# A hybrid decoder layer on eight cores: new turns for the sample requests' key and value slabs, a thirteenth weight slab, earlier output products, first tokens through GpSimd's queue

**Profiler page.** How to read it: one execution, slowest core, us unless ns; L and a number is a source line. 1 busy time by engine, 2 the same in 40 slices (tenths; PEclk the granted TensorE clock), 3 DMA queues, 4 the chain that set the end, 5 groups by cost and what they waited for, 6 DMA issues and landing times.

```text
span 1893.2 us, 41234 instructions; the slowest of 8 cores (1877.8 to 1893.2 us)
## 1 busy us (share of the span) xinstructions
PE 1757.6 (93%) x14480; PEld 1127.0 (60%) x14480; DVE 919.3 (49%) x2133; ACT 944.4 (50%) x1799; POOL 220.6 (12%) x421
## 2 busy tenths in 40 slices
PE   6999999689899989999968999999999996999997
PEld 3665567455567757676736556666665673556664
DVE  3221678865622152157766641152218687755214
ACT  4322667866533342267976741252137776774122
POOL 1111121100102111011100000010101110000100
PEclk9999999899899989999989999999999998999998
DMA  9997889816989999668965635594844985433651
GB/s 188 164 158 123 137 140 168 137 28 113 187 137 160 174 182 174 108 112 128 173 115 90 148 63 91 101 189 78 146 68 84 158 149 92 90 67 58 118 91 67
DMA packets 69767, 234.56 MB, mean 124 GB/s; under 512 B 8352, under 2 KB 13088, under 8 KB 68768
## 3 DMA queue, kind: packets, MB, share of 16 engines
q0 software_dynamic: 60048, 208.23, 66.4%
q1 hardware_dynamic: 9520, 23.68, 4.1%
HBM read 428.16 MB, written 13.38 MB: 233 GB/s over the span
## 4 chain that ended last, share of the span: by engine, by line
PE 80%; DVE 7%; ACT 5%; issue 4%; DMA 4%; DVEq 0%; ACTq 0%; SPq 0%; POOL 0%; POOLq 0%
PE ps L437 50%; PE ps L490 16%; PE ps L584 4%; PE ps L551 3%; DMA ring<-wgu 2%; PE ps L458 1%; DMA ring<-vs 1%; PE ps L446 1%; PE ps L538 1%; ACT L193 1%; DVE yg_a L1051 1%; DMA TX_a<-x_in 1%; DVE yg_a L1025 1%; DVE yg_b L1025 1%; PE ps L527 1%
## 5 line engine op out<-in xcount | busy, mean ns | idle before, releaser
L437 PE MATMUL ps<-yg_a,ring 128*128 128x384 bf16 x2976 | 512.1, 327 | 7.4 <-DMA ring<-wgu 6.3
L437 PE MATMUL ps<-yg_b,ring 128*128 128x384 bf16 (+1 forms) x2976 | 455.2, 309 | 0.2 <-DVE Y_a L1128 0.2
L437 PEld LDWEIGHTS ps<-yg_a,ring 128*128 128x128 bf16 x2976 | 289.8, 98 | 198.9 <-issue 13.3
L437 PEld LDWEIGHTS ps<-yg_b,ring 128*128 128x128 bf16 x2976 | 290.8, 98 | 143.7 <-issue 1.3
L1065 DVE TENSOR_TENSOR big_b<-Cp_b,ps 128x384 bf16<-128x384 f32 (+1 forms) x132 | 67.2, 509 | 247.0 <-PE ps L437 241.3
L816 ACT ACTIVATE Cp_b<-ps 128x384 f32<-128x384 f32 (+1 forms) x132 | 60.0, 454 | 240.0 <-PE ps L437 233.8
L1065 DVE TENSOR_TENSOR big_a<-Cp_a,ps 128x384 bf16<-128x384 f32 x132 | 72.4, 553 | 216.6 <-PE ps L437 211.7
L490 PE MATMUL ps<-big_a,ring 128*128 128x384 bf16 x1056 | 176.9, 326 | 0.0
L193 ACT ACT_TABLE_LOAD x133 | 170.6, 1283 | 3.4 <-PEq L243 1.1
L816 ACT ACTIVATE Cp_a<-ps 128x384 f32<-128x384 f32 x132 | 64.2, 490 | 203.8 <-PE ps L437 197.8
L490 PE MATMUL ps<-big_b,ring 128*128 128x384 bf16 (+1 forms) x1056 | 158.5, 308 | 0.0
(11 more groups left out here) (275 smaller groups left out, 2332.9 us busy)
## 6 DMA issues: line engine op xcount, KB each, us to landing
ring<-wgu POOLq DMA_DIRECT2D x132, 512.0 KB, 10.4
ring<-wd POOLq DMA_DIRECT2D x66, 512.0 KB, 7.1
ring<-win POOLq DMA_DIRECT2D x48, 512.0 KB, 10.7
ring<-taps POOLq DMA_DIRECT2D x48, 512.0 KB, 11.9
ring<-wout POOLq DMA_DIRECT2D x24, 512.0 KB, 12.0
ring<-kTs POOLq DMA_DIRECT2D x16, 512.0 KB, 15.7
ring<-vs POOLq DMA_DIRECT2D x16, 512.0 KB, 14.5
ring<-taps POOLq DMA_DIRECT2D x24, 256.0 KB, 11.4
```

What stands on the lines that cost most here:

```text
L437: ins = pe.matmul(out, l, m, start=(k == 0), stop=(k == n - 1))
```

**Old kernel.**

- median of 3 runs: 1893.2 us (1889.99 to 2190.1)
- the profiled execution's own time: 1894.77 us
- its span, slowest core (core 3): 1893.2 us
- the 8 cores: 1877.8 to 1893.2 us
- TensorE busy: 1757.6 us (93%)
- VectorE, ScalarE, GpSimd busy: 919.3, 944.4, 220.6 us
- HBM read, over the span: 428.16 MB, 233 GB/s with the writes
- mean granted clock of the slowest core: 0.968

**Computes.**

```python
def decoder_layer(x, conv4_buf, lru_h0, conv31_buf, mem_k, mem_v, p):
    x = x + 0.5 * rmsnorm(swiglu(rmsnorm(x, ...), ff1...), ...)          # f0
    mix, ... = token_mixer(rmsnorm(x, ...), ...)                         # mx
    x = x + rmsnorm(mix, ...)
    x = x + rmsnorm(memory_attention(rmsnorm(x, ...), mem_k, mem_v, p['w_q'], p['w_o']), ...)   # at
    x = x + 0.5 * rmsnorm(swiglu(rmsnorm(x, ...), ff2...), ...)          # f1

def token_mixer(h, conv4_buf, lru_h0, conv31_buf, p):
    z_x, z_g, z_v, z_gate = jnp.split(h @ p['w_in'], ...)     # 1024 -> 4096
    xc, _ = causal_dwconv(z_x, ..., width 4)
    lru, _ = rg_lru(xc, ...)                                  # gates, scan over positions
    y_lru = jax.nn.gelu(z_g) * lru
    glu = z_v * jax.nn.sigmoid(z_gate)
    c, _ = causal_dwconv(glu, ..., width 31)
    y_conf = jax.nn.silu(layernorm(c, ...))                   # over 1024 channels
    return jnp.concatenate([y_lru, y_conf], axis=-1) @ p['w_out'], ...

def memory_attention(h, k, v, w_q, w_o):                      # 4 heads of 256, 256 memory tokens
    q = h @ w_q
    prob = jax.nn.softmax(q @ k^T / 16)
    return (prob @ v) @ w_o
# d_model 1024, d_ff 2816; prompts: k, v from mem_prompt; samples: k, v from caches, per request
```

**Change tried.** It does six things. The order of the steps on every engine (TURNS, and the PSUM banks that go with it) is new; in it the last steps of stream s, with their key and value slabs, come later, among the steps of the second pass. The ring has 13 slabs in place of 12, for which one small tile moves into another's memory. In half a the first 8 products of the output are made ahead of the layer norm's results for 4 banks in place of 2 (still 2 in half b), and they are made in two pieces, products 0 to 5 and 6 to 7, the first of which waits for channel 5 of the recurrence in place of channel 7. The first tokens of both halves are asked for by GpSimd, in the same queue as the slabs, and slabs 1 and 4 wait for them no longer. At the end of half b's last FFN, GpSimd does the last 2 of the 8 chunks of the multiplication with the norm and of the residual's addition.

```diff
-NRING = 12
+NRING = 13
...
-EARLY = 2
+EARLY = {"a": 4, "b": 2}
+CUT = 6
...
     "tensor": turns(
...
-        "2ba3b5aba3ba7b4aba4b6a3ba3b4a2b2aba3b4ab2a20ba3b3abab6ab9a3bab2a4b3a4b3a2b5a18bab2aba2b8sb16s3ba2sbs2a2sa4b3asb3s2a2s2asa5ba4ba3b2ab5a11ba"
-        "2b3ab3sa2bsb3sb3a2b4sbab2ab7absb4aba9b2ab2abs2babs2bab2ab2a2ba5b3a3b3ab6absasaba2s2b3sbsabsb3sa2sa6b5ab3ab2a3b3a13b5a8b3ab10ab2ab2a15b5a6b"
...
+        "a7ba2ba3b3ab4ab3aba2b4a4b3ab2a20b5a3b2a2b2a3bab6ab5a2bababa4b4a6b2ab6a14b12sb10sbsb3ab2a5b2as2a2sa2sbs2a2s2bsa2b2sabsba4ba4b4a4sba2ba4b2sa"
+        "4b3a2sb19sab4sab2a6b3aba7sa2baba3sa4b6a2sbasa4b3sab12sba3b3saba4b8a2b3ab5sb5a2b2ab2a4bab2sa7ba4b3ab2aba2b2a3bsa3b3a19ba2sa2b3a4b7abasb2a2b"
+        "a6sa2b2ab6a4b2a4b2a4ba6bab6aba5b3abab3ab7ab6aba3b2a2b2a6b2a6b2a2b2abab3a3b5abab7a10ba3b3a2bab11a29b5ab7abab5a3b2a3b7a2ba7bab2a2b4a9ba15b2a"
...
+            def out_early(si, g, d, k0, k1):
+                sid = g.sid
+                n = n_in(sid, si, "mx")
+                sv = slab(si, "mx", "out", d)[:, :].rearrange("p (k f) -> p k f", k=16)
+                if k0 == 0:
+                    bank(("y", si, "mx", sid, d), act_norm, "yg", si, "mx", sid, d)
+                if d == 0:
+                    pe.wait_ge(*dve_mix("ylru", si, sid, k1 - 1))
+                b = ps[bank_of["y", si, "mx", sid, d]]
+                for k in range(k0, k1):
+                    pe.matmul(b[:, :n], sv[:, k, :], g.big[:, k, :n], start=(k == 0), stop=False)
...
-                for d in range(EARLY):
-                    yield
-                    out_half(si, g, d, 0)
+                for k0, k1 in ((0, CUT), (CUT, 8)):
+                    for d in range(EARLY[sid]):
+                        yield
+                        out_early(si, g, d, k0, k1)
...
-                for d in range(9):
+                top = 6 if (si, tag, sid) == (PASSES - 1, "f1", "b") else 8
+                for d in range(top + 1):
...
+            def first_x(g):
+                sid = g.sid
+                at, n = X_BLOCK[sid, 0]
+                for q in range(4):
+                    pool.dma_start(out=flat(g.TX[:])[:, 2 * q * W:2 * (q + 1) * W], in_=x_in[:, at + 2 * q * n:at + 2 * (q + 1) * n]).then_inc(
+                        *in_x0[sid, q].up(0))
+
             for n, key in enumerate(slabs.order):
                 src = source(*key)
+                if n == 0:
+                    first_x(HA)
                 if n == 1:
-                    pool.wait_ge(*in_x["a", 3](0))
-                if n == 4:
-                    pool.wait_ge(*in_x["b", 3](0))
+                    first_x(HB)
...
+            n = n_out("b", PASSES - 1, "f1")
+            pool.wait_ge(*act_norm("yrstd", PASSES - 1, "f1", "b"))
+            for d in (6, 7):
+                pool.tensor_tensor(out=HB.yg[:, d, :n], in0=HB.yg[:, d, :n], in1=HB.rstd[:, :n], op=ALU.mult).then_inc(*pool_norm.up("ygr", PASSES - 1, "f1", "b", d))
+            for d in (6, 7):
+                pool.wait_ge(*pool_norm("ygr", PASSES - 1, "f1", "b", d))
+                pool.tensor_tensor(out=HB.x[:, d, :n], in0=HB.x[:, d, :n], in1=HB.yg[:, d, :n], op=ALU.add).then_inc(
+                    *pool_norm.up("x", PASSES - 1, "f1", "b", d))
```

More of the change, by code:

```diff
@@ L40 @@
-EARLY = 2
+    "012345012435012435012435012435012435012435012435014235014235014235014235014235014235014235014235014235014235104325140325140325140324032510"
+    "324351204351204205134254132405132401235412304123504235104235123512340513453402153402530125340125412305143205314202020202053143513541541532"
+    "041532041532041532043210254310254310254304320512403512340513254013254012350412354012354021534012540312540312540312540312540312540312540312"
+    "540312540312540312540312540312540312540312540312450124530124530215340215340215031205312054321054321054321054321054321054321054321054321054"
@@ new lines @@
+    "321054321054321054321054321405231450231450231540315240315430152403152403152405214502134502345102451403520314532354051423051423153105432054"
+    "312053125410325410324513242051342424242420513420542054205134205134205134205134521302413540213540213540213540213540354215420341520341520341"
+    "250341253041253041253041253041253041253041253041253041253041253041253041253041530415304152304513204513204513204513204513204531204531204531"
+    "204531204531204531204531204531204531204531204532104532014530214530214530214530124531240513245012345012345013205143205143251425143025120543"
@@ L44, in turns @@
+    "105241351032410325410352410524152424530145230140521413052414141414130524132143214320514320514320514320512045304512430251430251430251430251"
+    "435014203145320145320145321045321054320154320145320145320145320145320145320145320145320145320143201432051432051420514325140")
+EARLY = {"a": 4, "b": 2}
+CUT = 6
 def turns(text):
@@ L57 @@
     "tensor": turns(
-        "a8b4a3b2a2b2a5ba2b7a2b5a2bab2a5b3a4b3ma2b6m3b2mam3bma2b4ab3maba2bamb3a4ba4bab4a5b3a7m2a3bab4a5ba3b2a4ba7b2aba2ba2b4a5b12ab3ab5ab5a4b2a2b4a"
-        "2ba3b5aba3ba7b4aba4b6a3ba3b4a2b2aba3b4ab2a20ba3b3abab6ab9a3bab2a4b3a4b3a2b5a18bab2aba2b8sb16s3ba2sbs2a2sa4b3asb3s2a2s2asa5ba4ba3b2ab5a11ba"
-        "2b3ab3sa2bsb3sb3a2b4sbab2ab7absb4aba9b2ab2abs2babs2bab2ab2a2ba5b3a3b3ab6absasaba2s2b3sbsabsb3sa2sa6b5ab3ab2a3b3a13b5a8b3ab10ab2ab2a15b5a6b"
-        "ab3a2ba7b3ab4a2bab2a2b2a3b3a4ba7ba2b2aba2b4a5b10aba3b8a4ba2ba2b6a3ba2b2a3b10a2b2a6b5a2ba6b7a4b5a2b3aba21b2a4b3ab13a8b8a3b2a2ba11baba6ba5b2"
@@ L62 @@
-        "a3ba5b4ab19ab2a4b2a3b7a2ba9ba3ba4b2ab4aba4b10a2b6a2b2a8b6a8babab4ab4a2b2a5b8a3ba3b4ab7aba7b3a3ba6baba5b6a6babab6a2b2a5ba2b2ab7ab3ab11a2ba3"
-        "b3ab2aba2ba7b2ab4a2b2a3ba3bab4aba7b3a4ba4baba6b4ab2a5b10ab2abab6a4b3abab7a11b4a3b5a4baba3b2a2b5ababa3b5a2b2a2b5ab2a23b3ab2ab6ab6a3b5a5b4a3"
-        "ba3b3ab4a20bab2a2ba6bab6aba2b6ab10a2b3a2b5a5ba6baba3bababab3a5bab7a2b3a3b10a9b4aba3b2ab2ab2ab4a2b6a9b2a3b2ab2ab13"),
-    "scalar": turns(
[L66 to L73, removed]
@@ L74 @@
-    "vector": turns(
[L75 to L83, removed]
@@ new lines @@
+        "a8b3a2b5a4b2a6b13a6babab6mabab3a3mambam2a2m2b2ama2mbab3a5ma3b2mb4a3ba2b2a7ba2ba3b6mbma2bab4a5ba3b2a7ba9b8a7b10a2b7a3b5a2b3a2b6a6b7abababab"
+        "a7ba2ba3b3ab4ab3aba2b4a4b3ab2a20b5a3b2a2b2a3bab6ab5a2bababa4b4a6b2ab6a14b12sb10sbsb3ab2a5b2as2a2sa2sbs2a2s2bsa2b2sabsba4ba4b4a4sba2ba4b2sa"
+        "4b3a2sb19sab4sab2a6b3aba7sa2baba3sa4b6a2sbasa4b3sab12sba3b3saba4b8a2b3ab5sb5a2b2ab2a4bab2sa7ba4b3ab2aba2b2a3bsa3b3a19ba2sa2b3a4b7abasb2a2b"
+        "a6sa2b2ab6a4b2a4b2a4ba6bab6aba5b3abab3ab7ab6aba3b2a2b2a6b2a6b2a2b2abab3a3b5abab7a10ba3b3a2bab11a29b5ab7abab5a3b2a3b7a2ba7bab2a2b4a9ba15b2a"
@@ new lines @@
+        "b5ab2abab18ab2a3bab5a5ba12b3ab5a6b2a2b4ab7a2b10a4baba3ba2ba2b2a3b3a2ba3b11a8b3a3b4ab5aba7b3a8ba3ba3b2aba3bab3a6bab10ab16aba4bab5a9babab2ab"
+        "ab2a2ba3ba8bab8ab4a5ba3b3a3ba12b6ab2a7b9a2b6a2b3a4b2ab8a3b4a2b2ab2ab4a7bab3a10b6abab3a2baba2b8a26b4ab2abab2ab12a5ba3b5aba3baba2b2abab3a19b"
+        "3a8bab5a2b3a2b16a2b2a2b6a8ba5baba6b5aba5b9abab8aba4b3aba9b2abab8a3ba4b4ab5ab3a6b8ab6"),
+    "scalar": turns(
+        "ia10b8ab2a2ba3b7a4m2bm6b3mab2a2m2am2am2bmambaba2ma2bmb2ababa6b3mbma3ba3ba5ba2ba3b2abebecbcb2ab3cb2c2e2ba2c2b2cbf2c3d2bad3e2f2dbdc2badcd2c3"
+        "df2b2d3e2d3cacacf2c3bd2bd4e2f2c2ba2c4e2c2ad2abdcd3f2c3bdbdade2d3f2cbeced2f2cdc3d3c6d2cd2ad2a10da3b3abab3a2b4ab2a2baba2ba2ba5b4ab3abababab2"
+        "a2b2a10b16sb3sba3b2sa3sabsa2sba2bsabab2a5baba4b8a3sa2b2a2b2asb9ab2sba3b2a5ba2sa2b3absa2bab6sab4ab2ab6ab2ab2a2bababa2baba2baba2sba4ba2b2aba"
+        "basa2b2a11b2a2b3sababa6b2a2ba6b2a2bab2abab5ae2b4cac4be2bab2f2d2c2bcdfcdc2dfad2ab2e2d4c2bacf2c3e2cacad2cdcdc2e2d2af2b2c2ad2bdcdc3d2f2d2b2de"
+        "2d3ca2c2ec3ebcaf2c2e2c3d2bc2f2dfcd2c3dbd3fcd3a3d3a12dad2ada2b3a2b6ababa2b2a2ba2ba2b4ab2a3b2ab2ab2ab2a13b2a8babab3ababab13a5b2a2b6a2b2abab2"
+        "ab2ab3a3b2a3bab2ab4ab5a2ba3babababab5a4ba2b2a2ba3ba3ba4b2a4b2abab3ab2ab2a2b2a3b6ab8a2bab2a4bab2aba2ba5b3a2ba2ba6ba2b2ab2a2b3ae2b2c2bacb2c2"
+        "b2e2a2cbc5b3af2d2bde2d2bc2af2c4d2bdf2d3e2d2ab2d4f2abc2d2bdcdcdcdce2ca2c2f2c3beaec2acd2bdc3d3f2e2d2ab2c2dce2cd2cdcf2c3fc3bd2cfd2ad2a2d2a8da"
+        "dad2a2da2b3ab2ab6a2b2a3ba5b2a2b3ab2aba2b3a2b2ab2a2baba10b3a8ba2bab2a2bab12a4b2abab5a4b2ab2ab2ab2ab2a2b2a3b5ab4aba2b2a5b5a2ba2b4aba3b4a2b5"),
@@ new lines @@
+    "vector": turns(
+        "eia9b8a2ba3b6a3bab3mbm2am5bamambm2am2bamamb2a3mabmb2a2ba3ba3b2mbma10b3a8ba3e2fa2b9ca3e3ceab8ce3cecb2abf2cb2cba2c3f4db2dbd2e3df3efdcbdbcdac"
+        "dcacdc2fb2df2ade3dedfbcd2bcdf2cf2cadbcadc2abd3e3dedcba2cacfcfcfc2e3fcedbdabdbdcf2dcfcdcd2cabcdfeabd3e2dfdecef3bedfcdc5d2c2d3c7a3d2a9d2a9d5"
+        "b3a2b9ab4ab3a2b2aba2baba2ba4ba2ba3ba3b15ab2a3b4sb4a4sbsa3sbasasba2b2sa4ba2ba3b5a8b4a5sb4ab4abab10sb2aba3b2a4saba4b3asab2sab5absb7ab3a2b8ab"
+        "2a2ba3bababa2b3a8sba5b2ababa2baba10basab2ab3a2ba2sa5ba6b4a8ba3eb2eb5ab2eafe2aeb8ac2a2c2b2cef2be2b2ebf4dcb3cdf4c3d3a2dabe2bdebed3ca2caf2c4e"
```

(33 more changed lines are left out.)

**Effect.** The edit saved 1.3% of the run time.

The changed kernel takes 1867.16 us (median of 4 executions, 1866.42 to 1870.7). The ratio is 0.9865, 95% interval 0.9853 to 0.9878, so 25.5 us less; the two medians, of which the one before takes in an execution of 2190.1 us, lie 26.9 us apart. The prediction was 1871 us, in the range 1852 to 1886.

What follows compares the result with a forecast made beforehand. TensorE, busy for 93% of the span, was taken to set the time, so gains lie only where it waits or runs below full clock. The terms 12 + 2 + 3 + 3 + 1.9, about 22 us, take 1893 to 1871 us, range 1852 to 1886.

Steps and rivals of the forecast that it cites:

- The largest term: End of pass 0, 445 to 700 us: moving the last sample key and value slabs later returns 12 of 37 us.
- The ring: End of pass 0: 13 slabs ask for each slab one slab earlier; counted within the 12 us for later sample slabs.
- Early products for two more banks: Mixer: two more banks of eight products per pass fill waits for normalised channels, 9.9 us, and take back some 3 us.
- The layer norm's sums: Mixer: of TensorE's 36.8 us wait over three passes, only other turns could fill any; 2 us gained.
- The start: TensorE's chain waits 15.6 us for slabs asked for only after the tokens landed; 3 us gained, as both share one bandwidth.
- The end: Last multiplication and addition: two chunks, 0.93 us each on VectorE, moved to GpSimd save 1.9 us if it finishes meanwhile.
- The way to the other side: Second mixer, from 870 us: delayed slabs collide, four held banks stall the other half; 10 us more wait, 1898 us.

**Why the total was right and its largest reason wrong.**

The kernel became 25.5 us faster (1.35%); by the mean span over the cores, which the differences below go by, 22.7 us. The main cause is the new order of steps with the thirteenth slab that it needs: with these two alone the mean is 1870.4 us against 1884.8 us before, 14.4 us less. Of this the slab brings 4.6 us and the order 9.8 us. Within the order the one place that a run isolates is the border of passes 0 and 1, where half b's next products now cover half a's norms: with this cover alone taken from the changed kernel it takes 7.6 us more. The other parts bring 8.3 us together, one of them at a loss. Along a chain of kernels, all measured, in us (the last step crosses chips, which differ by 1.2 us for the same kernel):

| kernel | mean over cores | difference |
|---|---|---|
| before | 1884.8 | |
| with a ring of 13 slabs | 1880.2 | -4.6 |
| and the new order of steps and banks | 1870.4 | -9.8 |
| and the first tokens in GpSimd's queue, the early products in two pieces, GpSimd's share at the end | 1868.8 | -1.6 |
| and four banks of early products in half a (the changed kernel) | 1862.1 | -6.7 |

- **The largest term, 12 us from later sample slabs, had the wrong mechanism.** The prediction saw a DMA share of 0.92, TensorE idle for 21 us and a clock of 0.93 in one stretch, and tied them to the sample keys and values loaded there. With 94% of the bytes of these slabs taken away, the kernel before gained only 1.7 us and the changed kernel 1.8 us. Most of the idle time and all of the low clock at the border stayed, at a DMA share of 0.69: TensorE was busy for 73.65 of 80 us there at a clock of 0.89, as with the bytes (73.62, 0.89). Nor was the peak lowered: the DMA share of that stretch rose to 0.96. What the new order does there is to let half b end its FFN 15 us ahead of half a in place of 7, and to put nine pairs of b's next FFN products beside a's norms; TensorE is then busy for 78.3 of 80 us at 0.98. The stretch with the gain was named rightly, but a busy DMA beside an idle TensorE was taken for its cause. TensorE's waits that named these slabs came to 6.0 us (3.2 for keys, 2.8 for values) on the slowest core, half of what was forecast. The waits for the squares that ScalarE makes for the norms, 19.6 us in total and 4.0 of them at this border, were read past; the new order takes those at the border away, though not the total, which is 20.8 us after.
- **The sum came out near by luck.** Of its terms, which make 22 us, that of 12 us is worth under 2 us as it was reasoned; the ring's 4.6 us, which were not counted apart from it, and the order's 9.8 us, whose main cause was not named, stand in its place. The early products were counted 3.7 us too small and the end 4 to 6 us too large, and these errors cancel for the most part.
- **The ring was not given a term of its own.** A thirteenth slab alone, in the old order, is worth 4.6 us, and TensorE's waits for slabs fall from 8.8 to 2.0 us as a mean over the cores. It is also what allows the new order, in which TensorE asks for a slab while the one 12 before it is still in use.
- **Early products for two more banks: right in kind, 3 us forecast, 6.7 us measured** (with two banks in place of four the changed kernel takes 1868.8 us in place of 1862.1 us). The size was taken from one line of waits, 9.9 us before. In the new order the third normalised channel is sent back only 8.8 us after the first early product, with two banks or with four; TensorE waited 3.5 us for it with two banks and 1.9 us with four, and the 16 products that were made meanwhile didn't have to be made later.
- **The layer norm's sums, 2 us forecast:** the wait fell from 36.8 to 32.4 us, by twice the forecast. It is down to 31.8 to 32.4 us with the new order and ring alone, so other turns did it, as was reasoned.
- **The start, 3 us forecast for slabs asked for earlier, had the wrong reason.** With the first tokens by SyncE and the old waits, but in the new order, half b's first FFN ends at 222.7 us as a mean over the cores, with them in GpSimd's queue at 220.1 us (same chip and order; the other parts of the change act only later): 2.6 us. But with the tokens by SyncE TensorE waits there for no slab; ScalarE waits for a small table that lands behind the tokens, and makes half a's first squares at 14.36 us in place of 5.27 us in the kernel before. So the new queue mostly repairs what the new order costs. Set beside the kernel before, the start gave little: until the end of half b's first FFN TensorE is idle for 17.3 us before and 16.0 us after, with waits for slabs of 2.1 and 0.3 us.
- **The end, 1.9 us forecast, failed in sign.** VectorE was to be relieved of four of its 16 operations. While GpSimd works, VectorE's operations start 1.27 us apart in place of 0.47 us, and GpSimd's four take 5.2 us; both together take 8.9 us where VectorE alone takes 7.6 us. Without the share the kernel takes 1858.0 us in place of 1862.1 us, of which the traces show 2.3 us. The engines take turns. The Trainium skill says this on the page SBUF — State Buffer, section Who interferes with whom: "A DVE instruction with two SBUF inputs contends with a GpSimd instruction that reads SBUF", and what they contend for is an exclusive lock. The trace agrees: 1.27 us is one operation of VectorE, 0.47 us, and 0.80 us more. The page GPSIMD Engine Reference of the Trainium skill, section 3.1, has 4497 ns for such an addition over 2048 elements on GpSimd, by proportion an estimate of 0.84 us for 384; the 0.80 us agree.
- **The way to the other side,** a collision in the second mixer and stalls by held banks, didn't come: from 870 to 1060 us TensorE's idle time is 27.1 us, 29.0 us before.

What stays open: how the order's 9.8 us divide, beyond the border, over the later border and the second and third mixers, where the two traces show some 5 us less idle time each (28.8 and 24.0 us, 20.4 and 14.9 us), a part of it filled by the early products; what the place of the samples' steps, without their bytes, is worth; and what the two pieces of the early products bring. The 1.6 us of the chain's third step, less the 2.6 us won at the start and plus the 2.3 us lost at the end, leave an estimate of 1.3 us for the pieces, about as much as the two means are uncertain by. If GpSimd's share costs only the 2.3 us of the traces and not 4.1 us, the four banks are worth 8.5 us rather than 6.7 us (1868.8 less 2.3 less 1858.0).

**What to carry to other kernels.**

When TensorE idles while the DMA is nearly full, read its waits, and take the bytes away before you move them: a cut of 94% of the suspected bytes costs one run and here moved 1.7 us. With two interleaved halves, let one be ahead, so that its matrix work can stand beside the other's norms: a lead of 15 us with such a cover was worth 7.6 us, and putting one half first at a lead of 7 us cost 6.9 us. When the order of steps changes, look also at what each engine's first step waits for: a small table behind the tokens cost 2.6 us. Don't give GpSimd elementwise work with two operands in SBUF while VectorE is doing the same on the critical path: here it cost 2 to 4 us.

**What the hardware showed that was not expected.**

- VectorE and GpSimd, both multiplying or adding two SBUF operands of 128x384 in float32, take turns: VectorE's 0.47 us from start to start become 1.27 us, and four operations of each together take 5.2 us, where VectorE alone needs 3.8 us for eight (8 x 0.47).
- Time below full clock is not all lost time. At the border without its cover TensorE was idle for 8.1 of 80 us at a granted clock of 0.91, which reads as 8.1 + 0.09 x 71.9 = 14.6 us; the changed kernel, read in the same way, loses 1.7 + 0.02 x 78.3 = 3.3 us. The difference of 11.3 us was worth 7.6 us. A likely reason, which no run isolates, is that the clock fell while TensorE had mostly short sums to do that waited for ScalarE anyway.
- TensorE's clock fell to half as it began to wait: in the kernel before it was 1.00 from 660 to 670 us, with TensorE busy for 9.6 us, 0.68 in the next 10 us, with 6.1 us busy, and 0.50 (1.2 GHz) in the 10 us after, with 8.0 us busy. From 690 us on, with products one after the other, it was 0.97 again.

```profile
660.00:670.00 10.00, 9.55 (x119) 6.44 (x116) 5.13 (x15) 5.96 (x14) 2.27 (x5) 1.00 1.04 172
670.00:680.00 10.00, 6.12 (x97) 3.56 (x97) 9.69 (x26) 6.51 (x18) 4.83 (x10) 0.68 1.01 154
680.00:690.00 10.00, 7.96 (x32) 4.03 (x32) 9.68 (x23) 4.82 (x9) 0.00 (x0) 0.50 1.04 185
690.00:700.00 10.00, 10.00 (x79) 7.75 (x78) 2.94 (x7) 1.88 (x5) 0.53 (x1) 0.97 1.06 182
```
